# Pairs of products in one half's convolution and down projection of a hybrid decoder layer

### What is the reference?

```python
h = rms_norm(x, norm_mix)
b_a, c_a, u_a, u_p, q_x, g_a, g_p, g_x = split(h @ w_in)
y_a = (b_a * causal_depthwise_conv(c_a * u_a, conv_w)) @ w_conv_out
y_p = grouped_linear(multiscale_causal_pool(u_p)) * pool_scale
y_x = memory_cross_attention(q_x, rms_norm(mem), w_kv) @ w_xattn_out
x = x + (sigmoid(g_a) * y_a + sigmoid(g_p) * y_p + sigmoid(g_x) * y_x) @ w_out
h = rms_norm(x, norm_ffn)
x = x + (silu(h @ w_gate) * (h @ w_up)) @ w_down
out = rms_norm(x, norm_final)
```

### What does the change do?

Half 1's C and U become a pair "C" with the seven products of the merge's pairs, U as the odd one. The sums of h (S1 to S4), made before by four instructions among the last four chunks of half 1's convolution, are made in two parts during the last two merges of half 0. In half 1's down projection two tiles of 128 tokens and two blocks of 512 output columns make a pair: seven products of 11 matmuls, 77 in place of 88. The sums of w_down (44 instructions of 512 columns) are put one by one between the sums of gate and up in half 1, from its chunk 3 on, and four slots of the weight ring, and other tiles, are kept for them; those of the activations (act) are made pair by pair.

```diff
-LASTB = ((0, 512), (512, 256), (768, 256))
+LASTB = ((512, 512), (0, 512))
...
+    pair_sets = {"C": ((1, C_A), (1, U_A)), "X": ((1, G_X), None), "A": ((1, G_A), (1, G_P))}
...
 # TensorE
         def pair_begin(q, j):
...
             pe.wait_ge(*at("loaded", even))
-            pe.wait_ge(*at("pair sums", q, j))
-            pe.wait_ge(*at("h sums"))
+            for i in range(NT):
+                pe.wait_ge(*at("h", 1, i))
             pair_product(q, "P1", j, b, pair_plain(even, 0, j), h_plain(0, 0), True)
             room((q + " odd", j), 1, b + 2)
+            pe.wait_ge(*at("T1", q, j))
+            h_ready("h S1")
...
+        def down_p4(p):
+            pe.wait_ge(*at("d P7 added", p))
+            down_product(p, "P4", banks.base[("dC", p)], act_block(2 * p + 1, 1), lambda m: d_sum("T4", m), False)
+
+        def down_pairs():
+            down_p1(0)
+            last_product(1, NF - 1)
+            down_p1(1)
+            for p in range(4):
+                if p == 0:
+                    down_p2(0)
+                if p >= 2:
+                    down_p1(p)
+                down_p5(p)
+                if p:
+                    down_p4(p - 1)
+                down_p6(p)
+                if p:
+                    down_p2(p)
+                down_p3(p)
+                down_p7(p)
+            down_p4(3)
...
-        for j in range(2):
-            conv(1, j, *[(lambda i=i: o_tile(0, i)) for i in range(3 * j, 3 * j + 3)])
-        conv(1, 2, lambda: o_tile(0, 6), lambda: o_tile(0, 7))
-        conv(1, 3)
-        for j in range(4, 8):
-            k = 2 * (j - 4)
-            conv(1, j, a=lambda k=k: score(1, k), c=lambda k=k: score(1, k + 1))
+        for j in range(8):
+            pair_begin("C", j)
+            pair_middle("C", j)
+            if j < 3:
+                o_tile(0, 3 * j)
+            elif j >= 4:
+                score(1, 2 * (j - 4))
+            if j != 3:
+                pair_end("C", j)
+            if j < 3:
+                o_tile(0, 3 * j + 1)
+            project("B", 1, j, ("in", 1, B_A, j // 2), "conv_ps")
+            if j == 3:
+                pair_end("C", j)
+            if j < 2:
+                o_tile(0, 3 * j + 2)
+            elif j >= 4:
+                score(1, 2 * (j - 4) + 1)
...
 # ScalarE, half 1's convolution
+        for j in range(4):
+            pair_keep("C", j)
+            pair_keep_2("C", j)
+            if j in (1, 2):
+                o_norm(3 * j - 1)
+            keep_pair_c(j)
+            if j < 3:
+                o_norm(3 * j)
+            tap0(1, j)
+            if j < 3:
+                o_norm(3 * j + 1)
...
 # VectorE
+        def h_sum(part):
+            c = slice(part * 256, part * 256 + 256)
...
+            tt(out["S1"], x21, x22, ALU.add).then_inc(*done("sum_dve", ("h S1", part)))
+            tt(out["S3"], x11, x21, ALU.subtract).then_inc(*done("sum_dve", ("h S3", part)))
...
+            tt(out["S2"], out["S1"], x11, ALU.subtract).then_inc(*done("sum_dve", ("h S2", part)))
...
+            tt(out["S4"], x12, out["S2"], ALU.subtract).then_inc(*done("sum_dve", ("h sums", part)))
...
         def merge_chunk(hf, j):
             a_merged(hf, j)
+            if j == 7:
+                pair_sums("C", 0)
...
             p_added(hf, j, po)
+            if j == 6:
+                h_sum(0)
+            if j == 7:
+                h_sum(1)
             x_merged(hf, j)
...
         for j in range(4):
-            if 3 * j <= NT + 1:
-                o_step(3 * j)
+            pair_odd("C", j, 1)
+            pair_odd("C", j, 2)
+            o_step(3 * j)
+            pair_sums("C", j + 1)
             c_times_u(1, j)
             if j < 3:
                 o_step(3 * j + 1)
+            taps(1, j)
             times_b(1, j)
...
         def gate_up(hf, c):
...
+            if hf == 1:
+                d_sums(c, 0)
...
+            if hf == 1:
+                d_sums(c, 1)
...
             up_1(hf, c)
+            if hf == 1:
+                d_sums(c, 2)
...
+        def down_pairs():
+            s_sums_a(0)
+            s_sums_b(0)
+            s_sums_c(0)
+            for p in range(4):
+                a, b = 2 * p, 2 * p + 1
...
+                dve.wait_ge(*at("d P5", p))
+                y_add(b, R, ("dY", p), ("d P5 added", p))
+                if p:
+                    dve.wait_ge(*at("d P4", p - 1))
+                    y_add(b - 2, L, ("dC", p - 1), ("y", 1, b - 2), ("emptied", ("dC", p - 1)))
+                if p < 3:
+                    s_sums_a(p + 1)
+                dve.wait_ge(*at("d P6", p))
+                y_add(a, R, ("dC", p), ("d P1+P6 added", p))
...
+                dve.wait_ge(*at("d P7", p))
+                dve.wait_ge(*at("d P5 added", p))
+                y_add(b, R, ("dC", p), ("d P7 added", p), *([("y part", 0)] if p == 3 else []))
+                last_norm(1, a)
+            last_tile()
```

More of the change, by code:

```diff
@@ L145, in ring_places @@
     new(*[("gu", 0, c) for c in range(4, NF)])
-    new(*[("gu", 1, c) for c in range(NF)])
+    new(*[("gu", 1, c) for c in range(4)])
+    new(*[("td", n) for n in range(4)])
+    kept.update(place[("td", n)] for n in range(4))
+    new(*[("gu", 1, c) for c in range(4, NF)])
     return place, before
@@ L165, in tmp_tiles @@
             order.append(("y", 0, i + 1))
-    order += [("y", 1, i) for i in range(NT)]
-    return {name: 2 + n % 5 for n, name in enumerate(order)}
+    tiles = {name: 2 + n % 5 for n, name in enumerate(order)}
+    tiles.update({("y", 1, i): t for i, t in enumerate((5, 1, 0, 4, 6, 5, 1, 0))})
+    return tiles
+DSUM = 3
+KD = NF // 2
 NST = 56
@@ L330, in pool_tiles, with d_block, d_sum, act_block @@
         return out, src, (6 if src == 5 else 5)
+    def d_block(kh, kc, nb):
+        return wdT[:, kh * KD + kc, nb * 512:(nb + 1) * 512]
+    def d_sum(n, kc):
+        if n == "T1":
+            return d_block(0, kc, 1)
+        i = kc * 3 + ("T2", "T3", "T4").index(n)
+        c = i % 4 * 512
+        if i < 16:
+            return rg(("td", i // 4), c, c + 512)
+        if i < 24:
+            return hb[(i - 16) // 2][:, i % 2 * 512:(i % 2 + 1) * 512]
+        if i < 32:
+            return T[2 + (i - 24) // 4][:, 0:TM].bitcast(BF16)[:, c:c + 512]
+        return wx[0][:, 1536:2048]
+    def act_block(i, kh):
+        return actT[:, kh * KD:(kh + 1) * KD, i * P:(i + 1) * P]
+    def act_sum(p, n):
+        if n == "S2":
+            return act_block(2 * p + 1, 0)
+        k = (p % 2 * 3 + ("S1", "S3", "S4").index(n)) * KD * P
+        return HA[:, :, :].rearrange("p k t -> p (k t)")[:, k:k + KD * P].rearrange("p (k t) -> p k t", k=KD)
+    scrap = wx[0][:, 0:D]
     h_sums = {"S1": atoms(40, 2), "S2": atoms(42, 2), "S3": wx[1], "S4": wx[0]}
-    pair_tiles = {"X": atoms(32, 2), "A": atoms(34, 2)}
+    pair_sets = {"C": ((1, C_A), (1, U_A)), "X": ((1, G_X), None), "A": ((1, G_A), (1, G_P))}
     def pair_slots(q, g):
-        return (("in", 1, G_X, g), ("PC", 1, g)) if q == "X" else (("in", 1, G_A, g), ("in", 1, G_P, g))
-    def pair_sum(q, n):
+        return tuple(("PC", 1, g) if p is None else ("in",) + p + (g,) for p in pair_sets[q])
+    def pair_sum(q, j, n):
         k = ("T1", "T2", "T3", "T4").index(n)
-        return pair_tiles[q][:, k * 512:(k + 1) * 512]
+        if q == "C":
+            tile = T[5][:, 0:TM].bitcast(BF16) if 1 <= j < 4 else atoms(38, 2)
+        else:
+            tile = atoms(32 if q == "X" else 34, 2)
+        return tile[:, k * 512:(k + 1) * 512]
+    def pair_kept(q):
+        return T[4][:, 0:TM] if q == "C" else xb(3)
+    def pair_odd_tile(q, j):
+        if q == "C":
+            return T[6][:, 0:TM] if j < 4 else xb(2)
+        return T[4][:, HALO:TH] if q == "X" else T[1][:, 0:TM]
     def pair_block(slot, kh, j):
@@ L517, in h_summed, with h_ready @@
             return lambda k: h_sums[n][:, k * 512:(k + 1) * 512]
+        def h_ready(name):
+            for part in range(2):
+                pe.wait_ge(*at(name, part))
         def pair_begin(q, j):
@@ L619, in gate_up, with down @@
             product("P7", hf, c, bC, we(512), sums("S3"), False)
-        def down(hf, i):
-            last = hf == 1 and i == NT - 1
+        def down(i):
             def group(b, kcs):
@@ L626, in group @@
                                  kc == 0, kc == NF - 1) for nb in range(2) for kc in kcs])
[L627 to L633, removed]
@@ new lines, in down_product, with down_p1 @@
+        def down_product(p, name, bk, x, w, first):
+            ins = None
+            for m in range(KD):
+                ins = engine.matmul(bank(bk), x[:, m, :], w(m), start=first and m == 0, stop=m == KD - 1,
+                                    skip_group_check=True)
+            return ins.then_inc(*done("down_ps", ("d " + name, p)))
+        def down_p1(p):
+            room(("dA", p), 1, (0, 6)[p % 2])
+            pe.wait_ge(*at("act", 1, KD - 1))
```

(235 more changed lines are left out.)

163 lines of the change are left out of this document (76 added, 87 removed).

### What did one profiled run look like?

One profiled execution on the slowest core, in us unless ns is written; L12 is line 12 of the kernel. 1 busy time (PEld: TensorE's weight loads), 2 busy tenths in 40 slices (PEclk: granted clock), 3 DMA queues, 4 the chain that ended last, 5 costly groups with the idle time before them and its releaser, 6 DMA issues.

```text
span 1096.6 us, 15264 instructions; the slowest of 8 cores (1093.0 to 1096.6 us)
## 1 busy us (share of the span) xinstructions
PE 1073.2 (98%) x5334; PEld 518.9 (47%) x5334; DVE 658.3 (60%) x834; ACT 386.2 (35%) x656; POOL 79.1 (7%) x153
## 2 busy tenths in 40 slices
PE   6999999999999999989999999999999999999997
PEld 3666555454544444434444444444444444444444
DVE  5535455365665665667889975466646556666223
ACT  5434343424212233333333342244434144444111
POOL 2101100101011010000010010021000000000000
PEclk9999999999999999999999999999999999999999
DMA  8999793388587979152354298499999544510232
GB/s 241 174 179 184 108 228 64 79 172 149 101 142 202 244 172 191 29 97 38 79 115 78 41 195 170 152 183 170 174 187 247 167 102 80 94 20 1 83 109 97
DMA packets 78922, 146.38 MB, mean 133 GB/s; under 512 B 46571, under 2 KB 46571, under 8 KB 78592
## 3 DMA queue, kind: packets, MB, share of 16 engines
q0 software_dynamic: 21456, 77.64, 42.3%
q1 hardware_dynamic: 57392, 67.78, 21.9%
HBM read 185.27 MB, written 23.07 MB: 190 GB/s over the span
## 4 chain that ended last, share of the span: by engine, by line
PE 90%; DVE 3%; ACT 2%; issue 2%; DMA 1%; SPq 0%; DVEq 0%; ACTq 0%
PE ps L377 59%; PE ps L578 23%; PE ps L504 8%; DVE tmp L1087 1%; ACT tmp L738 1%; DMA arena<-x 1%; DVE tmp L1158 1%; ACT tmp L796 0%; DVE smx L1188 0%; PE ps L390 0%; ACT L738 0%; ACT hA L738 0%; DVE kT L1087 0%; DVE hb L1090 0%; DVEq L78 0%
## 5 line engine op out<-in xcount | busy, mean ns | idle before, releaser
L738 ACT ACTIVATE tmp<-ps 128x1024 f32<-128x1024 f32 (+4 forms) x208 | 167.7, 828 | 183.1 <-PE ps L377 120.0
L1087 DVE TENSOR_TENSOR tmp<-ps,tmp 128x512 f32<-128x512 f32 (+3 forms) x154 | 138.9, 906 | 155.5 <-PE ps L377 140.5
L377 PE MATMUL ps<-arena,ring 128*128 128x512 bf16 (+1 forms) x1088 | 222.7, 360 | 0.2 <-ACT tmp L738 0.2
L377 PE MATMUL ps<-hA,ring 128*128 128x512 bf16 (+4 forms) x1088 | 202.0, 344 | 3.0 <-ACT hA L738 2.5
L377 PE MATMUL ps<-arena 128*128 128x512 bf16 (+1 forms) x854 | 181.6, 374 | 0.0
L377 PEld LDWEIGHTS ps<-arena,ring 128*128 128x128 bf16 x1088 | 106.4, 98 | 109.5 <-issue 0.5
L377 PEld LDWEIGHTS ps<-hA,ring 128*128 128x128 bf16 x1088 | 105.8, 98 | 92.9 <-issue 5.1
L377 PEld LDWEIGHTS ps<-arena 128*128 128x128 bf16 x854 | 83.5, 98 | 96.3
L578 PE MATMUL ps<-hA,ring 128*128 128x512 bf16 x528 | 128.3, 379 | 0.5 <-DVE vT L1087 0.5
L1087 DVE TENSOR_TENSOR arena<-tmp 128x1024 bf16<-128x1024 f32 x68 | 83.3, 1225 | 51.1 <-ACT tmp L738 47.7
L738 ACT ACTIVATE ps<-ps 128x512 f32<-128x512 f32 x60 | 34.9, 582 | 189.5 <-PE ps L578 143.3
(11 more groups left out here) (104 smaller groups left out, 912.4 us busy)
## 6 DMA issues: line engine op xcount, KB each, us to landing
ring<-w_in POOLq DMA_DIRECT2D x48, 512.0 KB, 13.4
ring<-w_gate_up POOLq DMA_DIRECT2D x44, 512.0 KB, 11.7
arena<-x SPq DMA_DIRECT2D x32, 512.0 KB, 8.8
tmp<-x_scr SPq DMA_DIRECT2D x24, 512.0 KB, 5.5
x_scr<-arena SPq DMA_DIRECT2D x16, 512.0 KB, 5.8
out<-tmp SPq DMA_DIRECT2D x15, 512.0 KB, 3.0
arena<-w_down POOLq DMA_DIRECT2D x11, 512.0 KB, 34.9
ring<-w_kv POOLq DMA_DIRECT2D x8, 512.0 KB, 17.9
```

Source lines behind the costliest of these rows:

```text
L377: ins = engine.matmul(o, l, r, start=s0, stop=s1)
L738: return engine.activation(out=out, in_=in_, func=func, **kw)
L1087: return engine.tensor_tensor(out=out, in0=in0, in1=in1, op=op)
```

### What were the times without the change?

| | before |
|---|---|
| median of 3 runs | 1096.83 us (1096.79 to 1140.17) |
| the profiled execution | 1098.19 us; span of its slowest core 1096.6 us |
| TensorE (PE) busy | 1073.2 us, 98% of the span |
| VectorE (DVE) busy | 658.3 us, 60% |
| ScalarE (ACT) busy | 386.2 us, 35% |
| granted TensorE clock, mean of a core | 0.995 to 0.998 |
| 950 to 1000 us (gate and up, half 1): PE, DVE, ACT | 50.0, 32.9, 23.0 us |
| 440 to 490 us (end of half 1's convolution): PE, DVE, ACT | 45.8, 35.3, 16.7 us |

### What was predicted before the run?

The prediction took TensorE, busy 98% of the span, as the bound: 16.4 us of matmuls saved plus a 4.2 us wait removed, less about 5.5 us of new waits, gives 15 us, so 1081.5 us (1076.5 to 1089 us).

### Did it help?

Change in run time: -0.71%.

The changed kernel takes 1091.45 us in the median against 1097.53 us of the kernel before in the same runs. The ratio is 0.9929 (95% interval 0.9913 to 0.9946), which is 7.8 us less (5.9 to 9.5), and within 2%. In some executions the cores of one die ran at a lower clock and took longer; the ratios and profiles are of the other executions. The forecast was 1081.5 us. The profiled execution took 1089.54 us.

A forecast was written before the change was run, and what follows sets the result against it.

The forecast's parts named there:

- 44 fewer matmuls at 216 ns: Down projection: two token tiles took 88 matmuls and take 77, over 11 x 4 pairs, at 216 ns each.
- The 44 sums of w_down: Gate and up: VectorE sums of 512 bf16 columns, 0.42 us each, three per chunk; 1.3 us more per 6.0 us chunk fits.
- 32 matmuls (6.9 us): Half 1's convolution: C and U of a chunk take 28 matmuls as a pair, not 32; 4 x 8 chunks saved.
- 4.2 us wait: Before the first X pair: TensorE's wait for the sums of h should go once they are made earlier; 4.2 us gained.
- 1.5 us at its start: Start of the convolution: new wait of about 1.5 us, as the second half of the h sums ends late for TensorE.
- 1 us where no output tile covers the pair: Convolution: new wait of 1 us where no output tile covers the pair's last addition.
- 1 us elsewhere: No place named: 1 us allowed for other new waits, within about 5.5 us in all.
- The strongest way to the other side: Convolution: VectorE falls behind and holds up P4 in every chunk, 3 us in each of eight, ending at about 1105 us.

### Why was the prediction wrong?

**What the change brought is the down projection.** The prediction gave 15 us; measured were 7.8 us (interval 5.9 to 9.5). With the pairs of token tiles in the down projection alone, and the convolution left as it was, the kernel took 1091.3 us (ratio to the kernel before 0.9937), against 1091.45 us with the whole change (0.9929). Half 1's gate, up and down took 7.8 us less (210.7 to 202.9 us, mean of the cores), and the end after the last matmul 0.5 us more. This part of the prediction held: 44 fewer matmuls at 216 ns are 9.5 us, and some 1.7 us go into waits at the first and the last pair. The 44 sums of w_down cost TensorE nothing, because VectorE, with 38.7 us of work in 50 us, still kept up.

**The convolution gained next to nothing: the sum mis-sized its new waits.** The prediction took 32 matmuls (6.9 us) and a 4.2 us wait off this part and put about 3.5 us of new waits against them: 1.5 us at its start, 1 us where no output tile covers the pair, 1 us elsewhere. The convolution, the merge and the gate and up behind it together took only 0.8 us less (463.0 to 462.2 us), so that 10.3 us (6.9 + 4.2 - 0.8) of new waits and slower matmuls were there. On core 1, whose clock stayed at 1.00 and where the three took 1.7 us less, the starts of the matmuls show 9.6 us of it. The convolution has 7.2 us: 3.0 at the wait of the next point, 1.4 at chunk 5's first products (the exponentials on ScalarE release the first of them), 1.0 at the sums of chunk 0's pair, 0.5 at chunk 2's P6, and 1.3 in pieces of under 0.3. The merge takes 1.8 us longer and gate and up 0.6 us. With the rest of the change kept, the place of the last softmax too, and C and U put back as plain products, these stages took 461.8 us (one profile, on another chip): the pair itself paid for nothing.

- *The largest new wait is one of order on ScalarE.* The 1 us where no output tile covers the pair was looked for at the pair's own last addition. In fact TensorE stood 2.8 to 3.3 us at the next chunk's P6. Chunk 3 has its P4 behind B and no tile after it, so chunk 4's pair begins at once; its P6 needs ScalarE's copy of P1, and ScalarE had tap 0 (the convolution's first tap) of chunk 3 ahead of that copy, waiting for VectorE's product of C and U, which waited for P4. With that one copy moved ahead of tap 0, the kernel took 1087.65 us (ratio to the kernel before 0.9904 in place of 0.9929), and the convolution 2.7 us less (1.7 us on core 1, which had lost no clock). Had VectorE set this wait, it would have moved whole to P4 and the time stayed; it did not. VectorE has a part in it on five cores, where its product stood behind weight sums that waited for a store of x1 (4.29 us on core 2): ScalarE stood idle 1.74 to 2.57 us ahead of tap 0 there, against 1.56 us on the other three. VectorE's order was changed in no run.
- *After the wait the clock fell on five of the eight cores.* On core 2 the granted clock was 0.68 in the 5 us that follow, a mixture of the two levels 2.4 and 1.2 GHz, and 1.00 on core 1. The convolution took 139.7 to 141.1 us on the cores that lost clock and 138.4 to 138.6 us on the others. With the copy moved, all eight cores were granted 1.00 there. The Trainium skill, "TensorE: Matmul & The Clock Gate", section "What's actually happening", has an idle array fall to 1.2 GHz until it has been busy again; the trace shows it on these five cores, while cores 0, 1 and 3 waited 2.84 to 3.05 us and kept 1.00.
- *The 4.2 us wait could not be taken off by itself.* The prediction read the row of waits as if what TensorE waited for were all that was late. With the sums of h made early and C and U plain, TensorE waited 3.7 us at the same place, for the copy of P1 behind the last softmax on ScalarE, and another 2.4 us at the start of the convolution, where the sums hold up the last product of half 0's merge. Only with the softmax put behind the copies as well did that wait go, and the merge fell from 160.2 to 155.6 us, waits and lost clock together. Nor was 4.2 us the whole price of the old wait: after it the clock fell on all eight cores, and the next 24 matmuls took 1.7 to 2.8 us more than 216 ns each. The changed kernel puts the softmax late, and got most of the 4.2 us, but two waits of 0.84 us stand there now. By the rows they end with the last z (the convolution's result times B) on VectorE and the last exponentials on ScalarE, and the program gives the first X and A products the PSUM banks that these two leave; no run changed the banks, so this is read, not tested. The merge of the changed kernel is 1.7 us longer than that of the kernel with plain C and U and the late softmax (157.3 and 155.6 us), and 2.3 us longer on cores whose clock did not fall in it (157.2 and 154.9 us); the two waits make up most of that.

The Trainium skill, "PSUM — Partial Sum Buffer", section "Engine vs sequencer instructions", calls the queues of ScalarE, VectorE and GpSimd strict first-in, first-out. The trace agrees: the copy of P1 started at 414.63 us, right behind tap 0 (413.57 us, 1.15 us long), though P1 had been ready some 4 us.

**The strongest way to the other side**, VectorE falling behind in every chunk (3 us in each of eight), did not come about: in chunks 0 to 2, with most VectorE work, no wait of TensorE for the odd parts' additions shows.

### What carries over to other kernels?

Count a change that saves matmuls by the order of the engines that feed the next product, chunk by chunk: where the piece of work that covered a latency is missing (the last tile, the change of stages), follow each helper engine's program order across the seam, and issue the copy that TensorE waits for ahead of work that itself waits. A wait in the row of waits names only the last of several arrivals; before it is put down as a gain, look what else ends within that time.

### What did the runs show of the hardware that was not expected?

The clock did not follow the length of the wait alone: cores 1, 3 and 5 all waited 2.84 us at chunk 4's P6; cores 1 and 3 kept 1.00 after it, and core 5 was granted 0.84 from 412 to 422 us. On cores 2, 4, 6 and 7 (3.06 to 3.26 us) it was 0.83, and on core 0 (3.05 us) 1.00. With C and U plain, all eight cores waited 2.38 us at the first output tile; from 348 to 354 us cores 0, 1 and 5 were granted 1.00 and the other five 0.72 to 0.79. After the 4.2 us wait of the kernel before, every core was granted 0.57 to 0.77 in a stretch of 5 us.
